# Streaming-encoder layer on eight cores: both B tiles worked per block of x, constants and bias table after load 5, softplus row spread by a matmul

**Profiler page.** The page is one execution under the profiler, slowest core; times in us unless marked ns, Lnnn a source line. Parts: engine busy times, 40 slices in busy tenths (PEclk is TensorE's granted clock), DMA queues, the critical chain, the costliest instruction groups (busy, mean ns, idle before and its releaser), DMA issues.

```text
span 261.2 us, 2898 instructions; the slowest of 8 cores (254.2 to 261.2 us)
## 1 busy us (share of the span) xinstructions
PE 228.1 (87%) x1108; PEld 120.3 (46%) x1108; DVE 123.7 (47%) x211; ACT 93.4 (36%) x165; POOL 9.9 (4%) x21
## 2 busy tenths in 40 slices
PE   6449999999998999999989997999999997745780
PEld 6235777657673838677634433343333332211210
DVE  1345888778286874857365555325422101202034
ACT  3246655762426938232142355003411110101023
POOL 7100101010000000100000000000000000000000
PEclk9658999999999999999999999999999999999997
DMA  6999999999999989489799999999999999999931
GB/s 162 221 217 327 348 331 319 364 304 325 340 349 326 343 317 330 174 253 321 264 321 311 338 316 356 338 345 335 346 341 335 345 349 336 338 312 296 346 157 40
DMA packets 12557, 79.26 MB, mean 303 GB/s; under 512 B 1872, under 2 KB 2032, under 8 KB 3584
## 3 DMA queue, kind: packets, MB, share of 16 engines
q1 hardware_dynamic: 11248, 76.81, 88.4%
q0 software_dynamic: 1008, 2.16, 3.6%
q10 hardware_dynamic: 288, 0.11, 0.2%
HBM read 78.29 MB, written 0.79 MB: 303 GB/s over the span
## 4 chain that ended last, share of the span: by engine, by line
PE 46%; DMA 13%; DVE 5%; ACT 4%; issue 1%; DVEq 0%; ACTq 0%
PE ps L426 20%; DMA ring<-wstream 13%; PE ps L757 6%; PE ps L444 4%; PE ps L446 4%; PE ps L445 3%; PE ps L632 3%; PE ps L621 1%; DVE cacc L1044 1%; PE ps L700 1%; PE ps L745 1%; ACT probs L903 1%; DVE x L1331 1%; DVE x L1328 1%; ACT L971 0%
## 5 line engine op out<-in xcount | busy, mean ns | idle before, releaser
L444 PE MATMUL ps<-xh,w_parts 128*128 128x512 f32 x80 | 34.2, 427 | 7.9 <-DVE xl L1082 7.9
L446 PE MATMUL ps<-xh,w_parts 128*128 128x512 f32 x80 | 32.7, 409 | 0.0
L445 PE MATMUL ps<-xl,w_parts 128*128 128x512 f32 x80 | 32.7, 408 | 0.0
L426 PE MATMUL ps<-ring,xn 128*64 128x512 f32 x136 | 31.5, 597 | 0.0
L1031 DVE TENSOR_TENSOR w_parts<-ring,w_parts 128x1024 fp32r<-128x1024 f32 (+1 forms) x19 | 22.0, 1165 | 19.4 <-ACT w_parts L785 19.4
L1307 DVE TENSOR_TENSOR hid<-ps,hid_odd 64x512 f32<-64x512 f32 x8 | 5.5, 683 | 45.2 <-ACT hid_odd L994 45.2
L1044 DVE SCALAR_TENSOR_TENSOR cacc<-pre,vec,cacc 128x512 f32<-128x512 f32 x30 | 22.4, 751 | 6.3 <-ACT cacc L797 5.6
L757 PE MATMUL ps<-ring,hid_t 128*64 128x512 f32 x88 | 20.9, 602 | 5.1 <-DMA ring<-wstream 5.1
L785 ACT CAST w_parts<-ring 128x1024 fp32r<-128x1024 f32 (+1 forms) x19 | 18.9, 997 | 14.1 <-DMA ring<-wstream 10.6
L444 PEld LDWEIGHTS ps<-xh,w_parts 128*128 128x128 f32 x80 | 15.9, 198 | 15.9 <-issue 7.5
L426 PE MATMUL ps<-ring,h_t 128*64 128x512 f32 x88 | 20.3, 596 | 2.1 <-DMA ring<-wstream 1.5
(11 more groups left out here) (249 smaller groups left out, 297.2 us busy)
## 6 DMA issues: line engine op xcount, KB each, us to landing
ring<-wstream SPq DMA_DIRECT2D x55, 1024.0 KB, 21.2
more<-wstream SPq DMA_DIRECT2D x15, 1024.0 KB, 16.3
x_raw<-xw SPq DMA_DIRECT2D x4, 512.0 KB, 13.0
ring<-wstream SPq DMA_DIRECT2D x2, 256.0 KB, 5.5
ring<-wstream SPq DMA_DIRECT2D x1, 512.0 KB, 17.8
rel_scratch<-relv_sb POOLq DMA_DIRECT2D x2, 256.0 KB, 9.9
bias<-rel_scratch POOLq DMA_DIRECT2D x2, 192.0 KB, 10.3
poolw_sb<-poolw POOLq DMA_DIRECT2D x1, 256.0 KB, 8.5
```

Source lines behind the costliest of these rows:

```text
L426: mm = pe.matmul(ps[h * OWN:(h + 1) * OWN, bank, :], x_t[:, k, :], slot(load)[:, kk * PANEL:(kk + 1) * PANEL], start=(k - first < 2), stop ...
L444: pe.matmul(ps[:, acc % 2, :], hi, xh[:, k, :], start=(k == 0), stop=False)
L445: pe.matmul(ps[:, acc % 2, :], hi, xl[:, k, :], start=False, stop=False)
L446: return pe.matmul(ps[:, acc % 2, :], lo, xh[:, k, :], start=False, stop=(k == KT - 1))
```

**Timings so far.**

| | us |
|---|---|
| median of 2 runs (lowest to highest) | 265.39 (264.63 to 266.15) |
| profiled execution, its own time | 263.05 |
| its span, slowest core (all cores) | 261.2 (254.2 to 261.2) |
| load 0's last part seen landed by ScalarE | 22.92 |
| first pass of the pooling input (u1), right after the dt product, starts | 65.94 |
| TensorE busy in 100 to 130 / 130 to 200 / 215 to 250 us | 30.00 of 30 / 66.44 of 70 / 23.28 of 35 |
| DMA busy share in the same stretches | 0.79 / 1.00 / 1.00 |
| rate of the weight stream, 20 to 40 us | 338 GB/s |
| granted TensorE clock, 5 to 10 / 10 to 20 / 20 to 40 us | 0.83 / 0.50 / 0.95 |

**Reference program.**

```python
h = rmsnorm(x, norm1_w)
gates, z, xbc, dt_raw, q, k, v, u = split(h @ w_in)
y_ssd  = ssd_mixer(z, silu(conv(xbc)), softplus(dt_raw + dt_bias), -exp(a_log), ...)
y_att  = swa_sink_attention(q, k, v, sinks, rel_bias)   # bias[head, bucket(key - query)]
y_pool = pool_mixer(u, pool_w, pool_scale)
x = x + (g_ssd * (y_ssd @ w_up_ssd) + g_att * (y_att @ w_up_attn) + g_pool * (y_pool @ w_up_pool)) @ w_out
x = x + square(relu(rmsnorm(x, norm2_w) @ w_mlp_in)) @ w_mlp_out
return rmsnorm(x, final_norm_w)
```

**Modification.** x comes in six transfers (one, one, two, two, one, one blocks), load 0 in two: the first holds the first half of both B tiles, the second the rest. TensorE works both tiles for each block, behind 34 instead of 11 warm-up matmuls, and then the sums for the norm, the dt rows and the bias values. The squares and their sum are made block by block. The row of softplus constants is loaded to one partition and spread by a matmul. GpSimd waits for load 5 and for the bias values, stores the bias table, issues the seven other constants, and then loads the bias.

```diff
+N_CONST = 7
+X_PARTS = [(0, 1), (1, 2), (2, 4), (4, 6), (6, 7), (7, 8)]
...
+            def load_b(part, loaded):
+                tiles_of = lambda a: a.rearrange("p (b k) -> p b k", b=B_TILES)
+                sp.dma_start(tiles_of(ring[:, 0, part * D:(part + 1) * D]), tiles_of(wstream[0])[:, :, part * D // 2:(part + 1) * D // 2])\
+                    .then_inc(loaded, 16)
+            load_b(0, first_loaded)
+            for n in range(3):
                 load_x(n)
-            sp.dma_start(ring[:, 0, first[2]], wstream[0, :, first[2]]).then_inc(w_loaded[0], 16)
+            load_b(1, w_loaded[0])
+            for n in range(3, len(X_PARTS)):
+                load_x(n)
...
         def _(pool):
+            FIRST_XS = UNITS[UNIT_OF["xs", 0]][0]
             pool.dma_start(eye_sb[:], eye).then_inc(eye_loaded, 16)
             pool.dma_start(relb_sb[0:32, :], relb).then_inc(rel_loaded, 16)
             pool.dma_start(onehot_sb[0:32, :], onehot).then_inc(rel_loaded, 16)
-            for buffer, source in [(row, bass.AP(rows.tensor, rows.offset, [[0, P], [1, R_ALL]])), (grp, grps), (later_sb, later),
-                                   (upto_sb, upto), (mask_sb, tokmask), (kmask_sb, kmask), (rcnt_sb, rcnt), (poolw_sb, poolw)]:
-                pool.dma_start(buffer[:], source).then_inc(const_loaded, 16)
-
+            pool.dma_start(row[0:1, :], rows).then_inc(rel_loaded, 16)
+            pool.wait_ge(w_loaded[SLOT[FIRST_XS]], times_loaded(FIRST_XS))
             pool.wait_ge(rel_ready, 1)
             for c in range(2):
                 pool.dma_start(rel_dram[:, c * OWN // 2:(c + 1) * OWN // 2], spread(relv_sb, 0, [[0, OWN // 2], [1, RELS]], 0, AH))\
                     .then_inc(rel_stored, 16)
+            for buffer, source in [(grp, grps), (later_sb, later), (upto_sb, upto), (mask_sb, tokmask), (kmask_sb, kmask), (rcnt_sb, rcnt), (poolw_sb, poolw)]:
+                pool.dma_start(buffer[:], source).then_inc(const_loaded, 16)
             pool.wait_ge(rel_stored, 32)
...
-            for _ in range(11):
+            for _ in range(34):
                 pe.matmul(ps[:, DT_BANK, 0:P], ones[:], ones[:], start=True, stop=True)
-            pe.wait_ge(first_lo_ready, 1)
             for k in range(KT):
                 pe.wait_ge(xl_ready, k + 1)
-                if k == KT // 2:
-                    pe.wait_ge(lo_ready, U_B + 1)
-                mm = feature_k(U_B, A_B, k)
-            mm.then_inc(split_used, 1)
+                pe.wait_ge(lo_ready, U_B + k // 4 + 1)
+                for b in range(B_TILES):
+                    column = (4 * b + k % 4) * P
+                    mm = feature_k(U_B + k // 4, b, k, column)
+                if k % 4 == 3:
+                    mm.then_inc(split_used, 1)
+            pe.wait_ge(sum_ready, 1)
...
+            pe.matmul(ps[:, REL_BANK, RELS:RELS + R_ALL], ones[0:1, :], row[0:1, :], start=True, stop=True).then_inc(rel_ps, 1)
 
             pe.wait_ge(diag_ready, 1)
             pe.matmul(ps[:, RINV_BANK, :], ones[:], diag.rearrange("p c q -> p (c q)"), start=True, stop=True).then_inc(rinv_ps, 1)
+            mid(U_KVC, 0, KVC_BANK, True)
             for n in range(1, 4):
                 mid(U_KVC + n, n, KVC_BANK, True)
...
-            dve.wait_ge(const_loaded, 16 * 8)
+            dve.wait_ge(row_ready, 1)
...
+            dve.wait_ge(const_loaded, 16 * N_CONST)
             own.link(dve.tensor_tensor(dt_sb[:], dt_sb[:], spread(mask_sb, 0, [[1, dts], [0, HEADS]]), ALU.mult))
```

More of the change, by code:

```diff
@@ L297, in build @@
         acc_free = sems("acc_free0", "acc_free1")
-        x_loaded = [sem(f"x_loaded{n}") for n in range(KT // 2)]
-        first_loaded = sems("first_loaded0", "first_loaded1")
-        first_hi_ready, first_lo_ready, window_half_used = sems("first_hi_ready", "first_lo_ready", "window_half_used")
+        x_loaded = [sem(f"x_loaded{n}") for n in range(len(X_PARTS))]
+        first_loaded, window_half_used = sems("first_loaded", "window_half_used")
         vec_loaded, wdt_loaded, eye_loaded, const_loaded, rel_loaded, rel_stored, bias_loaded, last_loaded = sems(
@@ L313, in build @@
             "cacc_ready", "taps_done", "conv_ready", "c_pre_ready", "c_acc_ready", "c_taps_done", "convc_ready")
-        rel_ps, rel_ready, bias_ready, kvc_ready, kv0_ready, kc_tp, k_ready, q_tp, qbd_zero, qbd_ready = sems(
-            "rel_ps", "rel_ready", "bias_ready", "kvc_ready", "kv0_ready", "kc_tp", "k_ready", "q_tp", "qbd_zero", "qbd_ready")
+        rel_ps, rel_ready, row_ready, bias_ready, kvc_ready, kv0_ready, kc_tp, k_ready, q_tp, qbd_zero, qbd_ready = sems(
+            "rel_ps", "rel_ready", "row_ready", "bias_ready", "kvc_ready", "kv0_ready", "kc_tp", "k_ready", "q_tp", "qbd_zero", "qbd_ready")
         att_s, att_max, att_exp, att_p, att_pt, att_pt_ready, att_o, ya_ready = sems(
@@ L348, in load_x @@
             def load_x(n):
-                sp.dma_start(x_raw[:, n:n + 2, :], xw[:, n:n + 2, :]).then_inc(x_loaded[n // 2], 16)
+                part = slice(*X_PARTS[n])
+                sp.dma_start(x_raw[:, part, :], xw[:, part, :]).then_inc(x_loaded[n], 16)
             def load_w(n):
@@ L439, in unit_parts, with feature_k @@
                 return w_parts[:, unit % SPLITS, 0, a:b], w_parts[:, unit % SPLITS, 1, a:b]
-            def feature_k(unit, acc, k):
-                hi, lo = unit_parts(unit, k * P, (k + 1) * P)
+            def feature_k(unit, acc, k, column):
+                hi, lo = unit_parts(unit, column, column + P)
                 pe.matmul(ps[:, acc % 2, :], hi, xh[:, k, :], start=(k == 0), stop=False)
@@ L452, in features @@
                 for k in range(KT):
-                    mm = feature_k(unit, acc, k)
+                    mm = feature_k(unit, acc, k, k * P)
                     if k == KT // 2 - 1 and unit == len(UNITS) - 1:
@@ L474, in _ @@
             pe.wait_ge(set_ready, 1)
-            for _ in range(11):
+            for _ in range(34):
                 pe.matmul(ps[:, DT_BANK, 0:P], ones[:], ones[:], start=True, stop=True)
-            pe.wait_ge(first_lo_ready, 1)
             for k in range(KT):
                 pe.wait_ge(xl_ready, k + 1)
-                if k == KT // 2:
-                    pe.wait_ge(lo_ready, U_B + 1)
-                mm = feature_k(U_B, A_B, k)
-            mm.then_inc(split_used, 1)
+                pe.wait_ge(lo_ready, U_B + k // 4 + 1)
[5 more added lines that the diff above has]
+            pe.wait_ge(sum_ready, 1)
+            for column, first in [(c, c * P) for c in range(TOK_TILES)] + [(R_MID0, T - BAND)]:
+                pe.matmul(ps[:, RTOK_BANK, column:column + 1], msum[:, first:first + P], ones[:, 0:1], start=True, stop=True)
+            for h in range(2):
+                mm = pe.matmul(ps[h * OWN:(h + 1) * OWN, RTOK_BANK, R_OWN:R_OWN + 1], msum[:, PRIOR:], ones[:, 0:1],
+                               start=True, stop=True)
+            mm.then_inc(rtok_ps, 1)
             pe.wait_ge(wdt_ready, 1)
@@ L491, in _ @@
             mm.then_inc(dt_ps, 1)
[L493 to L509, removed]
+            pe.wait_ge(rel_loaded, 48)
+            pe.matmul(ps[0:AH, REL_BANK, 0:RELS], relb_sb[0:32, :], onehot_sb[0:32, :], start=True, stop=True)
+            pe.matmul(ps[:, REL_BANK, RELS:RELS + R_ALL], ones[0:1, :], row[0:1, :], start=True, stop=True).then_inc(rel_ps, 1)
             pe.wait_ge(diag_ready, 1)
             pe.matmul(ps[:, RINV_BANK, :], ones[:], diag.rearrange("p c q -> p (c q)"), start=True, stop=True).then_inc(rinv_ps, 1)
+            mid(U_KVC, 0, KVC_BANK, True)
             for n in range(1, 4):
@@ L546, in _ @@
             pe.wait_ge(dta_ready, 1)
-            pe.wait_ge(const_loaded, 16 * 8)
+            pe.wait_ge(const_loaded, 16 * N_CONST)
             flat = dta.rearrange("p c h -> p (c h)")
@@ L774, in _, with hi @@
             own = Order(act, act_own)
-            def hi(unit, part=slice(0, D)):
+            def hi(unit):
                 load, half = UNITS[unit]
                 if unit == 0:
-                    act.wait_ge(first_loaded[part.start // (D // 2)], 16)
+                    act.wait_ge(first_loaded, 16)
                 else:
@@ L784, in hi @@
                     act.wait_ge(split_used, unit - SPLITS + 1)
-                nc.scalar.copy(w_parts[:, unit % SPLITS, 0, part], slot(load)[:, half * D + part.start:half * D + part.stop])\
-                    .then_inc(hi_ready if part.stop == D else first_hi_ready, 1)
+                nc.scalar.copy(w_parts[:, unit % SPLITS, 0, :], slot(load)[:, half * D:(half + 1) * D]).then_inc(hi_ready, 1)
             def bank_evacuated(acc):
@@ L824, in _, with square @@
             nc.scalar.activation(std[:, R_ANY:R_ANY + 1], eps[:], ACT.Sqrt)
-            hi(0, slice(0, D // 2))
+            hi(0)
             act.wait_ge(vec_loaded, 16)
[L827 to L834, removed]
+            def square(k):
                 if k >= 4:
@@ L837, in _ @@
```

(39 more changed lines are left out.)

**Outcome.** The kernel now needs 3.0% more time.

The changed kernel is slower: the ratio to the kernel before is 1.0302, 95% interval 1.0258 to 1.0346. Its median over 11 executions is 273.07 us. Some executions of both kernels were disturbed; the ratio leaves them out, while the median of 273.07 us and the 268.46 us of ten executions of the kernel before, timed with it, do not. On the 265.39 us measured before, the ratio is 8.0 us (6.8 to 9.2 us). The profiled execution took 271.99 us, its cores 264.6 to 270.2 us.

A forecast was written before the change was run, and what follows sets the result against it. TensorE's program was taken to bound the kernel up to about 130 us, the weight stream afterwards. The front's 5 us gain was lost in the wait for constants; 265.4 + 7 = 272 us, range 259 to 281 us.

The forecast's parts named there:

- both B tiles done some 2 us after the last block of x: Front on TensorE: worked per block, both B tiles end some 2 us after the last x block, before at 33.34 us plus 0.40 us.
- the constants at about 70 us: GpSimd's queue: pool weights issued at about 60 us plus 8.5 us to landing, so the constants are complete near 70 us.
- TensorE's next projection near 74 us: After the mask, 1.2 us to the product and 3.5 us for taps and weight split; TensorE resumes near 74 us, before 66 us.
- the gain of the front would be lost in the wait: The 5 us gained at the front are lost while VectorE waits at the mask for the constants.
- the end follow TensorE's delay almost one to one: Up to about 130 us TensorE's program bounds the kernel, so its delay moves the end almost one to one, in either direction.
- The term that was too small: TensorE resumes its projections 8 us late, near 74 us against 66 us; the sum adds 7 us to 265.4 us.
- the front alone would give about 260 us: Front without the queue's cost: k/v tiles about 5 us earlier, which alone would give about 260 us.
- TensorE's program was taken as the bound up to 130 us: TensorE, busy for all 30.00 us from 100 to 130 us, bounds the kernel up to about 130 us, the weight stream afterwards.
- The place in the queue: GpSimd's queue: load 5 at about 38 us, second store at 48 us, pool weights at about 60 us after one more wait.
- A third long wait: One more wait in GpSimd's queue, beyond the two counted, would make the time 281 us.
- the bias, said to be late as well: The bias loads, issued after the constants, land near 80 us, also late.
- The other side: GpSimd's queue takes the constants without waiting, they land by 53 us, time 260 us; faster by over 2% had 0.18.

**Why the prediction was right in direction and too small.**

**The cause of the loss.** Seven constants, the token mask and the pool weights among them, were held in GpSimd's queue behind load 5 and two stores of the bias table; VectorE stood 14.45 us at the mask for them, and TensorE 8.6 us for VectorE's product. The kernel before with only this new issue order took 1.0317 times its time, the whole change 1.0302. With the mask waiting for four small constants alone, and every transfer issued in the same order (only the bias loads went out earlier, the queue holding them less), the ratio fell to 1.0063; with the constants at the start and all the rest of the change kept, to 1.0034. With the constants ahead of the stores the mask waited no more, but then VectorE stood 13.06 us for the bias and the ratio was 1.0363: behind load 5 another order only moves the wait.

**What the forecast had right.** It had both B tiles done some 2 us after the last block of x (1.7 us). It put the constants at about 70 us (measured 68.2 us), TensorE's next projection near 74 us (73.55 us, before 65.94 us), and the end slower by 7 us; measured were 8.0 us. It also said that the gain of the front would be lost in the wait, and the issue order alone, with the old front, indeed took as long as the whole change. And it let the end follow TensorE's delay almost one to one: in the mean of the cores the pooling product came 9.7 us later than before and the span ended 9.7 us later.

**The term that was too small: TensorE's delay, put at 8 us where it resumes and counted as 7 us at the end.** Two things made it larger.

- The lateness at the restart was more than 8 us. The forecast's own terms, constants at 70 us, 1.2 us and 3.5 us, give 74.7 us and not 74 us, and it counted from the 65.94 us of one late core. In the mean of the cores the next projection started at 72.5 us, before at 63.5 us: 9.0 us late.
- The sum left out the clock. TensorE had nothing to do for 8.6 us, and its granted clock fell from 1.00 to 0.60 in 65 to 70 us, 0.50 in 70 to 75 us and 0.54 in 75 to 80 us, where 0.50 is the lower of its two levels, 1.2 GHz. The passes of the u1 unit started 0.43 us apart where they had started 0.23 us apart. From the start of that unit to the end of the z panel (the matmuls of z) behind it, 9.4 us went by on the slowest core, before 6.5 us; in the mean of the cores 8.3 and 6.5 us. The Trainium skill, page "TensorE: Matmul & The Clock Gate", "Part 1: The HAM clock gate", says that the throttled clock is the default state and that activity releases it; the trace agrees, with 1.00 again from 80 us on.

So the delay was 10.8 us at the end of the z panel, in the mean of the cores. About 1 us was given back by 94 us: before, TensorE had stood there for VectorE's attention weights (0.86 us on the slowest core), and now they were ready when it came. At the pooling product it was 9.7 us late, and the spans of the profiled executions differ by 9.0 us on the slowest cores. The ratio gives 8.0 us with 6.8 to 9.2 us as its interval, so the time alone could not tell 7 from 8; the traces do. With the mask waiting for four constants alone, the same term is seen once more: TensorE resumed 2.1 us late, was 4.0 us late at the end of the z panel, and the ratio was still 1.0063. No run held the clock up, so its share of the final time is read from the traces and not isolated.

In the changed kernel's profiled execution two of the eight cores also ran at a granted clock of 0.81 from 200 to 250 us. They ended at 268.5 and 268.6 us and were not the last. In the kernel before with only the new issue order every core had 1.00 there and the ratio was 1.0317, so the loss does not need it.

**The step that failed outright: "the front alone would give about 260 us", 5 us less.** The sum did not use it, as it let the wait swallow the gain. With the new front and the old issue times the ratio was 1.0034, about 266 us on the 265.39 us of before. Two things were wrong with it.

- The 5 us were read from the slowest core of one execution, whose second B tile ended at 33.74 us; another core of that execution had its tile done by 29 us. The k/v tiles, which the forecast put 5 us earlier, started 2.3 us earlier in the mean of the cores (28.6 against 30.9 us). In the mean of the cores the dt product started at 62.8 us before, and at 62.0 us with the new front and the constants at the start. With the constants kept away from the start (behind load 5, ahead of the stores) it was 59.7 us, 3.0 us earlier. The later arrival of x ate part of what the block order won: its last split ended at 19.6 us before, at 22.3 us in the changed kernel, and at 24.1 us with the constants at the start.
- TensorE's program was taken as the bound up to 130 us, because it was always busy. It was not the only one: near 70 us ScalarE's cast of a weight unit waited for its load on all eight cores, both before and with the new front, and VectorE's work up to the attention hangs on that cast. That unit came at 69.2 us before and at 70.2 us with the new front, so nothing was left of the gain. With the bias table's 0.9 MB left out of the traffic, that wait went and the new front was ahead, 259.58 against 260.71 us, with intervals of the ratios that overlap.

**The place in the queue: partly luck.** The forecast had the first store at 38 us and the pool weights issued at 60 us, after a second long wait ahead of them, and landed 8.5 us later. The first store went at 34.60 us; the second wait (7.41 us) stood ahead of the mask, a transfer of 2.5 KB; the pool weights were issued at 56.34 us and took 11.9 us. An issue 3.7 us too early and a landing 3.4 us too long nearly cancelled. A third long wait, for which the forecast had 281 us, did come (11.72 us), but ahead of the bias loads, where it cost nothing: the bias, said to be late as well, was not, as VectorE reached it at 84.31 us and did not wait.

**The other side.** That the queue would take the constants without waiting, with 260 us as the time, did not happen: the waits were 9.69, 7.41 and 11.72 us. Putting the constants ahead of the stores did spare the mask its wait, but then VectorE stood 13.06 us at the bias, and the ratio was 1.0363.

**What to carry to other kernels.**

Before small constants are moved behind bulk work, add up the queue that issues them, with each large transfer at its landing time under load, and set the sum against the first reader; and let a reader wait for its own constants and not for a count that takes in the largest and last of them. An engine that is always busy does not prove that it is the bound: look in the same stretch for a cast or a load that waits for DMA and feeds a later stage. A gain read from the slowest core should be read from all cores before it goes into a sum.

**What the runs showed of the hardware.**

Under the full weight stream (DMA share 0.98 or more) transfers of GpSimd's queue took 6 to 12 us to land, and their size said little of it: in the changed kernel 6.3 us for 2.5 KB, 11.2 us for 32 KB, 9.7 us for the 256 KB stores (median of two) and 11.9 us for the 256 KB of pool weights. The Trainium skill, page "DMA: Bandwidth & Descriptors", section "Anatomy of one DMA — SWDGE (gpsimd) path", fits a transfer of this kind with 2.0 us plus its bytes at 436 GB/s, an estimate of 2.6 us for 256 KB; here the measurement decides, and it is about four times that. The Trainium skill, the same page, section "SWDGE vs HWDGE vs iDMA", says that both kinds of queue share the same DMA engines, which take their queues in turn; no run here timed these transfers without the stream. What exactly makes GpSimd hold an issue until earlier transfers have landed was not isolated: it held the second store in every run that had the table, and one of the small constants or the pool weights in every run but the one that issued the constants behind load 5 and ahead of the stores. The kernels give this queue a scratch of 1024 bytes (`dynamic_dma_scratch_size=1024`), and no run changed that.

After 8.6 us without work in mid-kernel TensorE's granted clock was 0.50 to 0.54 from 70 to 80 us, and work that had taken 6.5 us took 9.4 us.

The removal of 0.9 MB from 79 MB moved the ratio from 1.0034 to 0.9901 (1.3%) with the new front, which could use it, and from 1 to 0.9958 (0.4%) with the old one, which could not.
